# Loading and splitting the first expert's weights during the output projection, and routing from unnormalised rows

**Profile.** The page is one execution under the profiler, slowest core; times in us unless marked ns, Lnnn a source line. Parts: engine busy times, 40 slices in busy tenths (PEclk is TensorE's granted clock), DMA queues, the critical chain, the costliest instruction groups (busy, mean ns, idle before and its releaser), DMA issues.

```text
span 2738.7 us, 66120 instructions
## 1 busy us (share of the span) xinstructions
PE 2628.1 (96%) x28056; PEld 2193.0 (80%) x28056; DVE 1952.0 (71%) x1870; ACT 1632.9 (60%) x1698; POOL 402.3 (15%) x450
## 2 busy tenths in 40 slices
PE   9999999999999999999999999998999999989998
PEld 7887788888887788897788888788777787786875
DVE  5557575465566665665775565679999999999997
ACT  5445654353356554455654355657877777877776
POOL 3314122121114122102022102023000000000000
PEclk9999999999999999999999999999999999999999
DMA  8773367667544666654477665368999999999997
GB/s 240 177 215 116 91 177 200 173 180 201 159 149 143 178 173 175 197 170 128 125 201 203 180 191 158 117 224 327 402 409 411 407 404 412 403 406 410 404 407 280
DMA packets 591478, 665.73 MB, mean 243 GB/s; under 512 B 24790, under 2 KB 512604, under 8 KB 591228
## 3 DMA queue, kind: packets, MB, share of 16 engines
q1 hardware_dynamic: 589936, 660.80, 71.3%
q0 software_dynamic: 704, 0.59, 0.4%
q10 hardware_dynamic: 588, 0.74, 0.1%
HBM read 661.01 MB, written 1.05 MB: 242 GB/s over the span
## 4 chain that ended last, share of the span: by engine, by line
PE 64%; DVE 14%; DMA 11%; ACT 6%; issue 3%; DVEq 1%; POOLq 0%; ACTq 0%; SPq 0%; POOL 0%
PE ps L2223 18%; PE ps L2224 17%; PE ps L2225 17%; DVE w_lo L1900 5%; DMA y<-in_moe_w_gate 2%; DMA w<-in_moe_w_gate 2%; ACT w_hi L1281 2%; DMA y<-in_moe_w_down 2%; DVE work L1900 2%; ACT ff L1281 2%; DVE ff L1900 2%; DMA mix<-in_moe_w_down 1%; DMA mix<-in_moe_w_gate 1%; DVE w_lo L1386 1%; DMA w<-in_moe_w_down 1%
## 5 line engine op out<-in xcount | busy, mean ns | idle before, releaser
L2223 PE MATMUL ps<-x_hi,w_hi 128*128 128x96 f16 (+2 forms) x5044 | 1082.3, 247 | 16.3 <-issue 4.8
L2224 PE MATMUL ps<-x_lo,w_hi 128*128 128x96 f16 (+2 forms) x5044 | 1081.8, 247 | 7.0 <-issue 7.0
L2225 PE MATMUL ps<-x_hi,w_lo 128*128 128x96 f16 (+2 forms) x5044 | 1081.5, 247 | 4.0 <-issue 4.0
L1386 DVE SCALAR_TENSOR_TENSOR w_lo<-w,w_hi 128x2048 f16<-128x2048 f32 (+4 forms) x338 | 692.2, 2059 | 316.0 <-ACT w_hi L792 314.6
L792 ACT ACTIVATE w_hi<-w 128x2048 f16<-128x2048 f32 (+4 forms) x338 | 561.4, 1670 | 87.8 <-PE ps L2225 70.3
L2223 PEld LDWEIGHTS ps<-x_hi,w_hi 128*128 128x128 f16 x5044 | 496.0, 98 | 72.3 <-issue 15.1
L2224 PEld LDWEIGHTS ps<-x_lo,w_hi 128*128 128x128 f16 x5044 | 495.9, 98 | 54.1 <-issue 9.3
L2225 PEld LDWEIGHTS ps<-x_hi,w_lo 128*128 128x128 f16 x5044 | 495.7, 98 | 49.0 <-issue 6.7
L1900 DVE SCALAR_TENSOR_TENSOR w_lo<-w,w_hi 128x2048 f16<-128x2048 f32 (+1 forms) x92 | 230.5, 2515 | 18.3 <-ACT w_hi L1281 18.0
L2223 PE MATMUL ps<-ff,w_hi 128*128 128x272 f16 (+1 forms) x880 | 243.3, 276 | 0.0
L2224 PE MATMUL ps<-ff,w_hi 128*128 128x272 f16 (+1 forms) x880 | 243.3, 276 | 0.0
(11 more groups left out here) (406 smaller groups left out, 4717.1 us busy)
## 6 DMA issues: line engine op xcount, KB each, us to landing
w<-in_ffn_w_up SPq DMA_DIRECT2D x176, 512.0 KB, 5.1
w<-in_moe_w_down SPq DMA_DIRECT2D x57, 1024.0 KB, 10.3
w<-in_w_in SPq DMA_DIRECT2D x112, 512.0 KB, 4.7
w<-in_moe_w_up SPq DMA_DIRECT2D x33, 1280.0 KB, 14.0
w<-in_moe_w_gate SPq DMA_DIRECT2D x31, 1280.0 KB, 13.2
mix<-in_moe_w_down SPq DMA_DIRECT2D x37, 1024.0 KB, 10.5
w<-in_mix_w_in SPq DMA_DIRECT2D x64, 512.0 KB, 5.0
mix<-in_moe_w_gate SPq DMA_DIRECT2D x22, 1280.0 KB, 13.2
```

What stands on the lines that cost most here:

```text
L1386: vec.scalar_tensor_tensor(k.w_lo[:, s, 0:size], k.w32[:, s, 0:size], WS, k.w_hi[:, s, 0:size], ALU.mult, ALU.subtract).then_inc(k.parts_r ...
L2223: pe.matmul(acc, w_hi, x_hi, start=first, stop=False)
L2224: pe.matmul(acc, w_hi, x_lo, start=False, stop=False)
L2225: return pe.matmul(acc, w_lo, x_hi, start=False, stop=last)
```

**Starting point.**

| what | value |
|---|---|
| median of 3 runs | 2740.18 us (2739.95 to 2741.45) |
| the profiled execution: its own time, its span | 2740.5 us, 2738.7 us |
| TensorE busy | 2628.1 us (96%) |
| VectorE busy | 1952.0 us (71%) |
| ScalarE busy | 1632.9 us (60%) |
| DMA over the span | 665.73 MB, mean 243 GB/s |
| DMA from 2000 to 2200 us | 409 GB/s, DMA share 1.02, TensorE busy 183.04 of 200 us |

**Reference program.**

```python
def rmsnorm(x, g):
    return x * lax.rsqrt(jnp.mean(x * x, axis=-1, keepdims=True) + NORM_EPS) * g

def second_block(x, ...):
    for l in range(DEPTH):                       # DEPTH = 2
        x = x + token_mixing(x, ...)             # ends with: merged @ w_out
        h = rmsnorm(x, ffn_norm_g[l])
        if l % 2 == 0:
            x = x + swiglu_2(h, ...)
        else:
            x = x + moe_swiglu(h, ...)
    return rmsnorm(x, final_norm_g)

def moe_swiglu(h, w_router, b_router, w_gate, w_up, w_down):
    logits = h @ w_router + b_router             # 8 experts
    top_v, top_e = lax.top_k(logits, 2)
    gate = softmax(top_v)
    ...
    # expert e: (silu(x @ w_gate[e]) * (x @ w_up[e])) @ w_down[e], 1024 -> 3584 -> 1024, float32 weights
```

**Change tried.** The load ring has seven buffers instead of six. Unit 0 of the first expert gets a load buffer and a parts buffer of its own and is loaded once the first branch unit is multiplied; unit 1 is loaded once the second projection unit is split. One of the seven buffers is used only after the row sums of squares. ScalarE and VectorE split units 0, 1 and 2 between the projection's evictions, in place of after the norm. The router's logits and the transposed rows are taken from `h * g`, without the factor 1/rms of each row, chunk by chunk as `h` comes; the factor (a column of 128 values per half) is applied when they are read from PSUM. Some memsets move from VectorE to GpSimd. In the first block, the two halves of the last gate unit are multiplied before the last transposes of the attention. In the last expert the square root table is loaded behind the last Silu, in place of at the end.

```diff
-W32_RING, PARTS_RING, E_AHEAD = 6, 5, 4
-FIRST_BESIDE = 3
+W32_RING, PARTS_RING, E_AHEAD = 7, 5, 4
+LATE_BUFFER, BEFORE_LATE = 2, 2
...
+def loaded_in(r, q, u):
     if r == 0:
-        at = q * E_UNITS + u
-        return at % n, at // n, max(at + 1 - n, 0)
+        g = q * E_UNITS + u
+        if g == 0:
+            return W32_RING, 0, 0
+        at = g - 1 if g <= BEFORE_LATE else g
+        s, before = at % W32_RING, at - W32_RING
+        free = 0 if before < 0 or before == LATE_BUFFER else before + (2 if before < BEFORE_LATE else 1)
+        return s, at // W32_RING - (s == LATE_BUFFER), free
...
     def expert_slot(r, u, q, c, n, src):              # SyncE
-        s, _, free = in_ring(r, q, u, W32_RING)
-        sp.wait_ge(k.parts_ready, free + (E_FIRST + SLOTS))
+        s, _, free = loaded_in(r, q, u)
+        g = u + E_UNITS * q if r == 0 else None
+        if g == 0:
+            sp.wait_ge(k.unit_done, S21["branch"].first + 1 + SLOTS)
+        elif g == 1:
+            sp.wait_ge(k.parts_ready, S21["wout"].first + 2 + SLOTS)
+        else:
+            sp.wait_ge(k.parts_ready, free + (E_FIRST + SLOTS))
+        if g == 4:
+            sp.wait_ge(k.merged_ready, 2 * DEPTH * KC)
+        if r == 0 and s == LATE_BUFFER and free == 0:
+            sp.wait_ge(k.rms_mean, 2 * DEPTH)
...
     def wout_squares(phase, l):                       # ScalarE
         ahead_only(phase, 0)
         root_ready()
         for c in range(KC):
+            if l == DEPTH - 1 and c == 0:
+                expert_split(0, 0, 0, own_wait=False)
+            if l == DEPTH - 1 and c == 4:
+                expert_split(0, 1, 0, own_wait=False)
+            if l == DEPTH - 1 and c == 6:
+                act.wait_ge(k.unit_done, S21["wout"].first + 2 + SLOTS)
+                expert_split(0, 2, 0, own_wait=False)
...
-    act.activation(k.warm[:, :], k.eps[:, 0:1], ACT.Exp)
-    act.wait_ge(k.unit_done, E_FIRST + SLOTS)
-    for u in range(E_AHEAD):
-        expert_split(0, u, 0)
-    act.wait_ge(k.lg_ready, 1)
-    act.activation(k.rt[:, :, 1], k.rt[:, :, 0], ACT.Exp).then_inc(k.lg_exped, 1)
-    act.activation(k.warm[:, :], k.eps[:, 0:1], ACT.Silu)
+    expert_split(0, 3, 0)
+    act.wait_ge(k.rms_mean, 2 * DEPTH)
+    act.activation(k.row_std[:, :], k.ps[:, ROW_SUMS_BANK, 0:2], ACT.Sqrt, bias=k.eps[:, 1:2]).then_inc(k.rms_std, 1)
+    act.wait_ge(k.row_inverted, 1)
     for t in range(2):
         act.wait_ge(k.xt_turned, t + 1)
-        act.activation(k.xt_hi[:, t, :], k.ps[:, 2 * t:2 * t + 2, :].rearrange("p b n -> p (b n)"), ACT.Copy).then_inc(k.xt_hi_ready, 1)
+        act.activation(k.xt_hi[:, t, :], k.ps[:, ROWS_BANK + 2 * t:ROWS_BANK + 2 * t + 2, :].rearrange("p b n -> p (b n)"), ACT.Copy,
+                       scale=k.row_rstd[:, t:t + 1]).then_inc(k.xt_hi_ready, 1)
...
+            if u == UP_UNITS + 1 and last:
+                root_ready()
...
-    take_high(0, SPREAD[0])
-    take_low(0, SPREAD[0] + 2)
+    take_high(0, 0)
+    expert_split(0, 4, 0)
+    take_low(0, 2)
+    act.activation(k.warm2[:, :], k.eps[:, 0:1], ACT.Exp)
+    act.wait_ge(k.lg_ready, 1)
+    act.activation(k.rt[:, :, 1], k.rt[:, :, 0], ACT.Exp).then_inc(k.lg_exped, 1)
+    act.activation(k.warm[:, :], k.eps[:, 0:1], ACT.Silu)
...
     def finish(done):
-        root_ready()
...
+    def weigh(first, last):                           # VectorE
+        for c in range(first, last):
+            vec.tensor_scalar(k.hg[:, c, :], k.h[:, c, META:T1], k.col2[:, DEPTH - 1, C2["ffn_g"] + c:C2["ffn_g"] + c + 1], None, ALU.mult).then_inc(k.hg_ready, 1)
...
+            vec.drain()
+            weigh(0, 4)
+            expert_split(0, 0, 0)
         add_chunks(2)
+        if l == DEPTH - 1:
+            vec.drain()
+            weigh(4, 6)
+            expert_split(0, 1, 0)
         vec.wait_ge(k.wo_half, DEPTH + l + 1)
...
+            vec.drain()
+            weigh(6, 7)
         unit_used(g + 3, 0)
...
-        rms_norm(2 * l + 1, l, C2["ffn_g"], to_parts=l == 0)
+        else:
+            weigh(7, 8)
+            expert_split(0, 2, 0)
+    vec.wait_ge(k.rms_std, 2 * DEPTH)
+    vec.reciprocal(k.row_rstd[:, :], k.row_std[:, :]).then_inc(k.row_inverted, 1)
...
-    expert_split(0, 0, 0)
     vec.wait_ge(k.routed, 1)
-    vec.tensor_tensor(k.lg[:, :, :], k.ps[:, 6:8, 0:EXPERTS], ...)
+    for t in range(2):
+        vec.scalar_tensor_tensor(k.lg[:, t, :], k.ps[:, LOGITS_BANK, t * EXPERTS:(t + 1) * EXPERTS], k.row_rstd[:, t:t + 1], k.rb[:, :], ALU.mult, ALU.add)
...
-    for u in range(1, E_AHEAD):
+    for u in range(3, E_AHEAD):
         expert_split(0, u, 0)
...
     def wout_norm(n, l, phase, x_hi, x_lo, chunk):    # TensorE
...
+                    if l == DEPTH - 1:
+                        turn_rows(0, 4)
             a.then_inc(k.unit_done, 1)
-        rms_norm(n, 6)
+        if l < DEPTH - 1:
+            rms_norm(n, 6)
+            return
+        turn_rows(4, 6)
+        pe.wait_ge(k.vec_evac, phase.base + 2 + 3)
+        logits(0, 6)
+        pe.wait_ge(k.squares_summed, 3 * DEPTH + n)
+        row_sums(k.prod[:, 0, :], first=True)
+        for c in (6, 7):
+            pe.wait_ge(k.rms_squared, n * KC + c + 1)
+            a = row_sums(k.sq[:, c, :], last=c == KC - 1)
+        a.then_inc(k.rms_mean, 1)
+        logits(6, 8).then_inc(k.routed, 1)
+        turn_rows(6, 8)
+        pe.wait_ge(k.vec_evac, phase.base + 2 + 4)
+        for _ in range(FILLERS):
+            pe.matmul(k.ps[:, FILLER_BANK, 0:P], k.mean_w[:, :], k.mean_w[:, :], start=True, stop=True)
...
-            if n == len(ITEMS1) - 1:                  # first block, attention
+            if n == len(ITEMS1) - 2:
                 side_half(8, 0)
             turn(n)
             if n >= 4 and (n - 4) % 3 == 0:
                 sum_values((n - 4) // 3)
+        side_half(8, 1)
         sum_values(7)
-        side_half(8, 1)
```

More of the change, by code:

```diff
@@ L96 @@
 SPREAD = (4, 0, 0)
+ROWS_BANK, LOGITS_BANK, ROW_SUMS_BANK, RANKS_BANK, FILLER_BANK = 4, 0, 1, 3, 2
+FILLERS = 4
 RANKS_SPREAD, RANKS_TAKEN, GATES_SUMMED, GATES_TAKEN, SUM_BEGUN = 1, 3, 9, 11, 15
@@ L275, in block_slots, with first_uses, split_in @@
     return COLUMNS[block] // P // 2 * CAP
-def in_ring(r, q, u, n):
+def first_uses(s):
+    return sum(loaded_in(0, 0, g)[0] == s for g in range(EXPERTS * E_UNITS))
+def loaded_in(r, q, u):
     if r == 0:
-        at = q * E_UNITS + u
-        return at % n, at // n, max(at + 1 - n, 0)
-    s = u % n
-    return s, (q - EXPERTS) * len(range(s, E_UNITS, n)) + (len(range(s, EXPERTS * E_UNITS, n)) + u // n), q * E_UNITS + max(u + 1 - n, 0)
+        g = q * E_UNITS + u
[5 more added lines that the diff above has]
+        return s, at // W32_RING - (s == LATE_BUFFER), free
+    s = u % W32_RING
+    return s, (q - EXPERTS) * len(range(s, E_UNITS, W32_RING)) + (first_uses(s) + u // W32_RING), q * E_UNITS + max(u + 1 - W32_RING, 0)
+def split_in(r, q, u):
+    if r == 0:
+        g = q * E_UNITS + u
+        if g == 0:
+            return PARTS_RING, 0
+        return (g - 1) % PARTS_RING, max(g - PARTS_RING + 1, 0)
+    return u % PARTS_RING, q * E_UNITS + max(u + 1 - PARTS_RING, 0)
 def gate_bank(e):
@@ L339, in allocate @@
     k.x_hi = sb("x_hi", [P, KC, T1], F16)
-    k.x_lo = sb("x_lo", [P, KC, T1], F16)
-    k.sq = sb("sq", [P, KC, T1], F32)
+    n = KC * T1
+    squares_and_low = sb("squares_and_low", [P, n + n // 2], F32)
+    k.sq = squares_and_low[:, 0:n].rearrange("p (c t) -> p c t", t=T1)
+    low = squares_and_low[:, n:n + n // 2].bitcast(F16)
+    k.x_lo = low.rearrange("p (c t) -> p c t", t=T1)
+    k.xe_lo = low[:, n - KC * CAP:n].rearrange("p (c s) -> p c s", s=CAP)
+    assert E_UNIT <= n + (n - KC * CAP) // 2
     ff = sb("ff", [P, EC * T2], F32)
@@ L387, in allocate @@
     k.y_lo = y[:, n_y:2 * n_y].rearrange("p (a b t) -> p a b t", b=4, t=T1)
[L388 to L393, removed]
+    pairs_at = 4 * (T1 + 2)
+    beside = sb("beside", [P, 2 * pairs_at + 2 * T1], F32)
+    loaded_w, loaded_mix = [w32[:, w] for w in in_w], [mix[:, at + j * E_UNIT:at + (j + 1) * E_UNIT] for j in range(2)]
+    k.e_w32 = [loaded_w[2], loaded_w[0], squares_and_low[:, 0:E_UNIT], loaded_w[1], loaded_mix[0], loaded_mix[1], y[:, 0:2 * E_UNIT].bitcast(F32),
+               beside[:, 0:E_UNIT]]
+    in_ff = EC * T2
+    own, first = (ff[:, in_ff - (j + 1) * E_UNIT:in_ff - j * E_UNIT].bitcast(F16) for j in (1, 0))
+    k.e_hi = [first[:, 0:E_UNIT]] + [w_hi[:, in_w[j]] for j in (2, 0, 1)] + [ff[:, free:free + n16].bitcast(F16), own[:, 0:E_UNIT]]
+    k.e_lo = [first[:, E_UNIT:2 * E_UNIT]] + [w_lo[:, in_w[j]] for j in (2, 0, 1)] + [work[:, 0:n16].bitcast(F16), own[:, E_UNIT:2 * E_UNIT]]
+    assert len(k.e_w32) == W32_RING + 1 and len(k.e_hi) == len(k.e_lo) == PARTS_RING + 1
+    assert free + n16 <= in_ff - E_UNIT and KC * T2 <= in_ff - 2 * E_UNIT
+    assert at + 2 * E_UNIT <= 48 * T2
     k.out_rows = k.w32[:, 0, :].rearrange("p (b n) -> p b n", n=D)
@@ L401, in allocate @@
     k.lat_sq = k.tmp
```

(90 more changed lines are left out.)

30 lines of the change are left out of this document (8 added, 22 removed).

**After the run.** Change in run time: -0.73%.

The kernel after takes 2720.51 us (2718.42 to 2724.12, 4 runs) against 2740.81 us before (2739.95 to 2741.67, 4 runs): a ratio of 0.9927 with a 95% interval of 0.9915 to 0.9939, 20 us less. The two profiled executions lie 22.2 us apart in span (2738.7 and 2716.5 us).

The account below looks back on a forecast made before the run. The expert stage was taken as bound by its loads, the end following the moment they run without a gap. About 12 us there, 1 us for the table and perhaps 1 us in the first block made 14 us: 2726 us, range 2720 to 2734.

Parts of the forecast that it names:

- the moved half units of the first block: First block: half units of the last gate unit moved ahead of the last transposes, perhaps 1 us gained.
- The expert stage: From projection to experts: closing two gaps ahead of the gapless load stream, together about 12 us gained.
- two units loaded in the empty stretch: Queue nearly empty from 1815 to 1825 us: units 0 and 1 load there, taking 6.4 us out of the later stream.
- the stop behind the routing: Load gap from about 1854 to 1861 us, behind VectorE's first split after routing: 6 of 7 us taken as won.
- of about 3 us for the next splits, behind the softmax of the gates: Possible new wait further on in place of the second gap, against which other VectorE waits behind 1865 us shrink.
- Routing from raw rows: Routing, freed of the full normalisation, moves forward from 1849 us by some 6 us.
- The square root table: At the kernel's end: its load, 1.28 us on the chain, gives about 1 us more.
- The way to the other side: Earlier splits and products delay the projection's evictions and VectorE returns gaps later: 2743 us; chance of slower 0.04.

**Why the time came out lower than the sum, and where the sum was right.**

The change made the kernel 20 us faster (ratio 0.9927); the prediction was 2726 us, 14 us faster, with a range of 2720 to 2734 us. At 2720.51 us the time lies half a microsecond inside the lower edge. That it lies inside is luck: one term of the sum was some 8 us too small, and another nearly 3 us too large.

- **The main cause.** Two things of about equal weight, and a small third. With only the order of TensorE's work at the end of the first block's attention changed, the kernel before took 2731.29 us against 2741.70 (ratio 0.9964, 9.9 us less); with that and the earlier weight split, 2731.46 us (0.9966, 9.3 us less). The rest of the way, from that kernel to the whole change, is 10.7 us by the ratios (0.9966 to 0.9927): 1.4 us for the square root table at the end and 9.3 us for the expert stage, where 40.3 MB of weights had been moved by 100 us after a fixed point at the last projection, against 35.9 MB before.
- **The step that failed** was "the moved half units of the first block perhaps 1 us". These are the two halves of the last gate weight tile, multiplied ahead of the last transposes instead of behind them. They were worth 9 us, 4.5 us in each of two layers. TensorE waited 2.9 us in each for the last softmax and its copies, and behind the wait its granted clock was low (0.61 for 4 us in the first layer, about 1.6 us more; 0.75 for 5 us in the second). The half units were ready work standing behind the waits; ahead of them they filled both and the clock stayed at 1.00. No row of that place stood behind the term, and TensorE's share over the whole kernel, 96%, doesn't show it.
- **The expert stage, counted with 12 us, gave 9.3 us** by the ratios; in single profiles it was 10 to 12 us. The terms were 6.4 us for two units loaded in the empty stretch and 6 us for the stop behind the routing. With the two loads held back, the kernel lost 5.8 us; with VectorE's splits of units 1 and 2 put back behind the routing, some 2.5 us, which the times alone don't prove. These two can't simply be added: with the loads held back the splits, the routing and TensorE's start came later as well. So that the stage is worth 9.3 us is shown; how it is shared between the early loads, the early splits and the earlier start of TensorE is shown in part only.
- **The wait "of about 3 us for the next splits, behind the softmax of the gates"** came, 3.3 us between 1850 and 1855 us. But it wasn't a loss that could be had back by itself. With the split of unit 4 ahead of the softmax one load left 5.2 us sooner, the next at the same time as before, and the kernel took 2721.45 us beside 2720.67 without it. Behind VectorE's order stands the ring of split parts: ScalarE's split of unit 5 waits until TensorE has finished the first unit, and VectorE then waited 2.67 us for ScalarE.
- **Routing from raw rows** was counted as bringing routing forward by some 6 us. In the traces it starts 13.0 us sooner, 9.3 us of them due to the first block, so the change itself gave 3.7 us; the first expert's rows, behind it, gained 5.4 us. What this alone is worth at the end wasn't tried.
- **The square root table** was counted with "about 1 us". From the last eviction to the first square took 2.10 us before and 0.71 us after, 1.39 us. The Trainium skill, "ScalarE: Activation LUTs", section "What ACT_TABLE_LOAD costs", gives about 1283 ns for the load and some 1380 ns of drain for a switch. The trace agrees with the first (1.28 us); of the second nothing is seen here, since the 1.39 us are the load and the 0.1 us or so of the small instruction behind it. In its new place the load held up ScalarE's next split by 1.5 us, of which 0.2 to 0.5 us were left at the end of the expert.
- **The way to the other side**, the projection's own evictions (the reading of its sums out of PSUM) delayed by the early splits, came in part and cost nothing that shows. The last two evictions stood 11.5 and 14.1 us behind the square root table of the projection before, and 13.5 and 15.0 us after: the first of them behind VectorE's split of unit 1, the second behind transposes that TensorE now does in between (1.04 us). The first expert's rows still gained 5.4 us over the table.

**What to carry to other kernels.**

Look for ready work that stands behind a short wait on the engine that is nearly always busy: a wait of 2.9 us cost 4.5 us here, since the engine came back at a lower clock, and changing the order of three lines gave half of the whole gain. Where loads bound a stage, count the bytes moved by a fixed time rather than single stops in the queue, and take the count of one kernel twice to see its scatter (0.9 us here); a stop that several engines hold in turn (the load buffer, the low split, the parts buffer, the product) moves to the next unit when one of them gives way.

**What was not expected of the hardware.**

**GpSimd and VectorE slow each other.** GpSimd's timeline, the sums of squares of the projection in the kernel before, where VectorE had little to do, and the marks of the experts' rows, where it split all the time:

```profile
1835.22 1.59 POOL L2104 TENSOR_TENSOR work<-work,sq 128x256 f32<-128x256 f32 x2 [3.50 <-ACT sq L890]
...
1855.85 24.93 POOL L2215 TENSOR_SCALAR mix<-slots,sel 128x96 f16<-128x96 f32 x14 [18.58 <-DVE sel L1928]
```

and the same in the kernel after, where VectorE's splits run beside the first and stop for a while beside the second (it waits 2.4 us of it for the gates), with the VectorE split beside the first:

```profile
1821.14 4.13 POOL L2179 TENSOR_TENSOR work<-work,squares_and_low 128x256 f32<-128x256 f32 x2
1825.91 4.04 POOL L2179 TENSOR_TENSOR work<-work,squares_and_low 128x256 f32<-128x256 f32 x2 [0.64 <-ACT squares_and_low L935]
...
1840.10 9.82 POOL L2295 TENSOR_SCALAR mix<-slots,sel 128x96 f16<-128x96 f32 x14 [4.88 <-DVE sel L2003]
...
1821.33 3.35 DVE L1604 SCALAR_TENSOR_TENSOR ff<-beside,ff 128x2560 f16<-128x2560 f32 x1
```

The second pair of sums again, with VectorE's splits of units 1 and 2 moved back behind the routing:

```profile
1826.11 1.64 POOL L2177 TENSOR_TENSOR work<-work,squares_and_low 128x256 f32<-128x256 f32 x2 [0.64 <-ACT squares_and_low L935]
```

The same two sums took 1.59 us alone and 4.13 us beside a split, the fourteen marks 24.93 us under continuous splits and 9.82 us with a gap between them; the split itself took 3.35 us instead of 2.81. The second pair of sums took 4.04 us beside the split of unit 1 and 1.64 us with that split moved away; in that run the marks took 25.00 us again. The Trainium skill, "SBUF — State Buffer", section "SBUF: two separate sides", says that the two share a pair of ports, and that when VectorE reads two SBUF inputs and GpSimd reads SBUF, whichever starts first holds the pair for the whole instruction. The split does read two, and the trace agrees in that each of the two engines takes longer beside the other; the lock itself no view shows.

**The clock's low stretch differs between executions of the same instructions.** Two runs whose first block alone was changed, the attention of the second block:

```profile
1675.00:1685.00 10.00, 10.00 (x60) 6.94 (x60) 6.06 (x8) 6.12 (x11) 7.72 (x11) 0.69 0.42 132
```

```profile
1675.00:1685.00 10.00, 10.00 (x71) 7.49 (x70) 6.47 (x9) 5.64 (x11) 7.35 (x11) 0.84 0.37 118
```

The first is the run with the earlier weight split, the second the one without; the instructions of this stretch are the same. The granted clock was 0.69 in one and 0.84 in the other, and some 50 us later 0.91 and 1.00; from 1593 to 1743 us the first fell back from 0.4 to 3.1 us, which is about the difference of the two profiles (2732.0 and 2728.6 us) though their medians agree. A difference of 3 us between two single profiles of this kernel says nothing until one has looked at where it arises.

Two executions of the kernel after, at the gather of the first expert's rows, show it without any difference in the program:

```profile
1840.00:1845.00 5.00, 1.71 (x32) 1.42 (x32) 4.38 (x4) 3.50 (x3) 4.90 (x5) 1.00 1.01 416
```

```profile
1840.00:1845.00 5.00, 2.74 (x32) 2.53 (x32) 4.41 (x5) 2.87 (x2) 4.87 (x5) 0.50 1.03 418
```

The same 32 products took 1.71 us at a granted clock of 1.00 and 2.74 us at 0.50.
